# Routed experts: up projection with stationary weights, gates at the copy out of PSUM

## The chip, the cores and the metric

One core of a Trainium2 chip runs the whole kernel. The metric is the device time of one execution in microseconds (us), as the median of several executions.

## The reference, cut to what matters

One layer of a decoder trunk: a token mixer of four branches, a layer norm, a mixture of 64 experts with top-6 routing plus a shared expert, and a last layer norm. The change lies in the routed experts:

```python
rows = n_blocks * MOE_BLK                       # MOE_BLK = 128
row_tok = jnp.full((rows,), n_tok, jnp.int32).at[dest].set(tok_sorted)
row_gate = jnp.zeros((rows,), jnp.float32).at[dest].set(gate_sorted)
...
def expert_block(args):
    tok, e = args
    h = xpad[tok]                               # 128 rows of 1024
    return (jax.nn.silu(h @ wg[e]) * (h @ wu[e])) @ wd[e]     # 1024 -> 256 -> 1024

y_rows = lax.map(expert_block, (row_tok.reshape(n_blocks, MOE_BLK), blk_exp)).reshape(rows, d)
routed = jax.ops.segment_sum(y_rows * row_gate[:, None], row_tok, num_segments=n_tok + 1)[:n_tok]
```

All of it is float32, with 1024 tokens.

## The kernel before

After the mixer, the merge and the routing, a hardware loop goes over blocks of 128 rows, two blocks to an iteration, each block with the weights of one expert (3 MB, double buffered, loaded by SyncE's queue). For each block VectorE builds a one-hot matrix (`one_hots`), TensorE turns it into row numbers and gates (`find`), VectorE makes the indices (`rows`), GpSimd gathers the 128 token rows, TensorE transposes them (`turn`), multiplies them with the gate and up weights (`up`), and ScalarE and VectorE form silu(g) * u * row gate (`gated`, `hide`). TensorE transposes this hidden tile, ScalarE copies it out of PSUM, TensorE does the down projection, ScalarE and VectorE copy one half each of the result out of PSUM, and GpSimd scatters it with an add into `acc` in HBM. The body for block b does, on TensorE, in this order: transpose of the hidden tile of b, find of b+3, up of b+1, turn of b+2, down of b. `CREDIT` gives each semaphore the start value that stands for free buffers.

Of the kernel before, what the change touches and what calls it, by code (L numbers as in the profile page):

```python
# [16 lines left out]
ALU, ACT, AX = mybir.AluOpType, mybir.ActivationFunctionType, mybir.AxisListType  # L17

P = 128
D = 1024  # L20
S = 1024
KD = D // P
NT = S // P
HALF = 512
# [1334 lines left out]
def experts(nc, d, c_at, early, work, w_gu, x1d, acc, x1_n, x1_t, scores, scratch, out, sem):  # L1359


    with ExitStack() as ctx:
# [6 lines left out]
        def const(name):  # L1369
# [40 lines left out]
            sem(n) for n in ('s_silu', 's_h', 's_ht', 's_ht_out', 's_down', 's_y', 's_acc_ready'))  # L1410
        acc_in = [sem('acc_in0'), sem('acc_in1')]
        w_gu_in, w_d_in, gathered = ([sem(f'{n}{i}') for i in range(2)] for n in ('w_gu_in', 'w_d_in', 'gathered'))
        oh_ready, idx_done, idx_ready, xt_done, xgt_ready, gu_done, sg_ready, h_ready, ht_done, ht_ready, down_done, \
            y_act, y_dve, scattered, gathers, so_ready = (
                sem(n) for n in ('oh_ready', 'idx_done', 'idx_ready', 'xt_done', 'xgt_ready', 'gu_done', 'sg_ready',
                                 'h_ready', 'ht_done', 'ht_ready', 'down_done', 'y_act', 'y_dve', 'scattered', 'gathers', 'so_ready'))
        scale, shift = sb('ln2_scale', [P, NT]), sb('ln2_shift', [P, NT])
        scale_done, normed, gained = sem('scale_done'), sem('normed'), sem('gained')
        ln_in2, eps_set2, mv_done2, sd_done2, row_done, out_stored, f_order = (
# [2 lines left out]

        CREDIT = ((gu_done, 2), (h_ready, 2), (ht_done, 2), (down_done, 2), (y_act, 1), (y_dve, 1), (xt_done, 1),
                  (ht_ready, 1))

        def trips(eng):

# [110 lines left out]
        def _(pe):  # L1540
# [41 lines left out]
            def up(blk, s, count):  # L1582

                pe.wait_ge(w_gu_in[s], count)
                pe.wait_ge(xgt_ready, blk + 1)
                pe.wait_ge(h_ready, blk + 1)
                for k in range(KD):
                    ins = pe.matmul(bank[s][:, :].rearrange('p (m f) -> p m f', m=2), x_gt[:, s, k, :],  # L1588
                                    w_gu[:, s, :, k, :], start=k == 0, stop=k == KD - 1)
                ins.then_inc(gu_done, 1)  # L1590

            def find(blk, s):
# [46 lines left out]
            def body(b, s, i, ahead1=True, ahead=True):  # L1639


                pe.wait_ge(h_ready, b + 3)
                pe.wait_ge(ht_ready, b + 1)
                for j in range(2):
                    ins = pe.transpose(bank[6][:, j * P:(j + 1) * P],
                                       hidden[:, s, :].rearrange('p (c k) -> p k c', k=2)[:, j, :], ident)
                ins.then_inc(ht_done, 1)
                if ahead:
                    find(b + 3, 1 - s)
                if ahead1:  # L1650
                    up(b + 1, 1 - s, 32 * i + 32 * (s + 1))
                if ahead:
                    turn(b + 2, s, 16 * i + 32)
                pe.wait_ge(w_d_in[s], 16 * i + 16)
                pe.wait_ge(ht_ready, b + 2)
                pe.wait_ge(y_act, b + 1)
                pe.wait_ge(y_dve, b + 1)
                for h in range(2):
                    for j in range(2):
                        ins = pe.matmul(bank[2 + h][:, :], hid_t[:, j, :], w_d[:, s, j, h * HALF:(h + 1) * HALF],  # L1660
                                        start=j == 0, stop=j == 1)
                ins.then_inc(down_done, 1)
            turn(1, 1, 16)
# [6 lines left out]
        @block.scalar  # L1670
        def _(act):
            def turned(blk, s):
                act.wait_ge(xt_done, blk + 2)
                act.wait_ge(gu_done, blk + 1)
                for h in range(2):
                    ins = act.activation(x_gt[:, s, 4 * h:4 * h + 4, :],
                                         bank[4 + h][:, :].rearrange('p (k c) -> p k c', k=4), ACT.Copy)
                ins.then_inc(xgt_ready, 1)

            def gated(blk, s):  # L1680
                act.wait_ge(gu_done, blk + 3)
                act.wait_ge(h_ready, blk + 1)
                act.activation(silu[:, s, :], bank[s][:, 0:FE], ACT.Silu).then_inc(sg_ready, 1)  # L1683

            def shared_gated(t):
                s = t % 2
                act.wait_ge(s_gu_done, t + 1)
                if t >= 2:
                    act.wait_ge(s_h, t - 1)
                act.activation(silu[:, s, :], bank[s][:, 0:FE], ACT.Silu)  # L1690
                act.activation(u_sb[:, s, :], bank[s][:, FE:2 * FE], ACT.Copy).then_inc(s_silu, 1)
            shared_gated(0)
            for t in range(NT):
                s = t % 2
                act.wait_ge(s_ht, t + 1)
                if t:
                    act.wait_ge(s_down, t)
                act.activation(hid_t[:, :, :], bank[4][:, 0:2 * P].rearrange('p (j c) -> p j c', j=2), ACT.Copy
                               ).then_inc(s_ht_out, 1)
                if t + 1 < NT:  # L1700
                    shared_gated(t + 1)
                else:
                    turned(0, 0)
                    gated(0, 0)
                if t == 0:
                    act.wait_ge(scattered, 32)
                if t >= 2:
                    act.wait_ge(acc_in[s], 16 * (t // 2))
                act.activation(s_row[:, s, :], x1_n[:, t, :], ACT.Copy, scale=ALPHA)
                act.wait_ge(s_down, t + 1)  # L1710
                for h in range(2):
                    ins = act.activation(s_acc[:, s, h * HALF:(h + 1) * HALF], bank[2 + h][:, :], ACT.Copy)
                ins.then_inc(s_y, 1)
            n = trips(act)

            def body(b, s, ahead1=True, ahead=True):
                act.wait_ge(ht_done, b + 3)
                act.wait_ge(down_done, b + 2)
                act.activation(hid_t[:, :, :], bank[6][:, 0:2 * P].rearrange('p (j c) -> p j c', j=2), ACT.Copy
                               ).then_inc(ht_ready, 1)  # L1720
                if ahead1:
                    gated(b + 1, 1 - s)
                if ahead:
                    turned(b + 2, s)
                act.wait_ge(down_done, b + 3)
                act.wait_ge(scattered, 16 * b + 16)
                act.activation(y_out[:, s, 0:HALF], bank[2][:, :], ACT.Copy).then_inc(y_act, 1)
            turned(1, 1)
            with act.Fori(0, n) as i:
                for s in range(2):  # L1730
                    body(2 * i + s, s)
            for s in range(2):
                body(2 * n + s, s, ahead1=s == 0, ahead=False)
            act.wait_ge(eps_set2, 1)
            for t in range(NT + 1):
                if t < NT:
                    act.wait_ge(mv_done2, t + 1)
                    act.activation(sd[:, t % 2:t % 2 + 1], mv[:, t % 2, 1:2], ACT.Sqrt, bias=eps[:, 0:1]
                                   ).then_inc(sd_done2, 1)
                if t:  # L1740
                    act.wait_ge(scale_done, t)
                    act.activation(rows2[:, t - 1, :], rows2[:, t - 1, :], ACT.Identity, scale=scale[:, t - 1:t],
                                   bias=shift[:, t - 1:t]).then_inc(normed, 1)

        @block.vector
        def _(dve):
# [101 lines left out]
            def rows(blk, s):  # L1848

                dve.wait_ge(idx_done, blk + 1)  # L1850
                if not isinstance(blk, int) or blk >= 2:
                    dve.wait_ge(xt_done, blk)
                    keep_rows(s)
                wait_f(dve.tensor_copy(found[:, s, :], bank[7][:, 8 * s:8 * s + 6]), blk, 1)
                wait_f(dve.scalar_tensor_tensor(idx_f[:, :], found[:, s, 2:3], const('neg_row'), found[:, s, 0:1],
# [10 lines left out]
            def hide(blk, s):  # L1866

                dve.wait_ge(sg_ready, blk + 1)
                dve.wait_ge(ht_done, blk + 1)
                dve.wait_ge(idx_ready, blk + 3)  # L1870
                dve.scalar_tensor_tensor(hidden[:, s, :], bank[s][:, FE:2 * FE], row_gate[:, 2 + s:3 + s], silu[:, s, :],  # L1871
                                         ALU.mult, ALU.mult).then_inc(h_ready, 1)
                dve.wait_ge(scattered, 16 * blk + 16)
                dve.tensor_copy(idx_out[:, s:s + 1], idx_kept[:, s:s + 1]).then_inc(so_ready, 1)

            def body(b, s, ahead1=True, ahead=True):
                if ahead:
                    rows(b + 3, 1 - s)
                elif ahead1:
                    keep_rows(1 - s).then_inc(idx_ready, 1)  # L1880
                if ahead1:
                    hide(b + 1, 1 - s)
# [1 line left out]
                    one_hots(b + 4, s)  # L1884
                dve.wait_ge(down_done, b + 3)
                dve.wait_ge(scattered, 16 * b + 16)
                dve.tensor_copy(y_out[:, s, HALF:D], bank[3][:, :]).then_inc(y_dve, 1)  # L1887
            one_hots(0, 0)
            one_hots(1, 1)
            rows(0, 0)  # L1890
# [80 lines left out]
```

## Time and profile before

| | us |
|---|---|
| median of 3 executions | 2496.18 |
| lowest, highest | 2492.4, 2507.52 |
| profiled execution, its own time | 2503.28 |
| its span in the trace | 2501.2 |
| TensorE matmul busy (PE) | 2313.7 (93%) |
| VectorE busy (DVE) | 970.4 (39%) |
| ScalarE busy (ACT) | 522.6 (21%) |
| GpSimd busy (POOL) | 502.0 (20%) |

From 1500 to 2400 us, which lies within the loop over the blocks, the DMA engines are about 94% busy and move 313 GB/s. The mean granted clock of TensorE over the span is 0.962 of full speed.

In the rows of the profile, PE is TensorE's matmul and PEld its weight load, which overlaps the matmul before it. A float32 matmul of the program is two instructions (passes) in the trace, a transpose is one. `e_bank` is PSUM in this stage; `work` names the buffers of weights, gathered rows and results.

### The profile page before, as it was taken

What the parts mean: (1) busy time and instruction counts of PE and PEld (TensorE: products, weight loads), DVE (VectorE), ACT (ScalarE), POOL (GpSimd) and SP (SyncE); (2) the same over time, 40 slices, a digit from 0 to 9 for tenths busy, and PEclk for the clock granted to TensorE, in tenths of its full rate; (3) what the DMA queues carried; (4) which work ended last, traced back from release to release, by engine and by line L of the source; (5) the groups of instructions that cost most, each with busy time, mean ns of one, the idle gap of its engine ahead of it and who ended that gap; (6) DMA issues with size and microseconds to landing.
All of it is one profiled execution on the core that took longest, in us unless ns stands there. A gap on an engine that the chain in (4) does not pass through costs nothing. (4 is left out here: it accounts for less than half of the span.)

```text
span 2501.2 us, 28818 instructions
## 1 busy us (share of the span) xinstructions
PE 2313.7 (93%) x9137; PEld 1439.8 (58%) x9138; DVE 970.4 (39%) x2280; ACT 522.6 (21%) x1085; POOL 502.0 (20%) x346
## 2 busy tenths in 40 slices
PE   7999999999999999689998999999999999999991
PEld 6887777677766666477454444444444444444440
DVE  2884524430555555386336122222222222222225
ACT  2112213331223333210112211111111111111112
POOL 2442222222221100011002312112122122121113
PEclk8999999999999999899998999999999999999995
DMA  5123112115211100376311489999999999999985
GB/s 165 44 84 97 39 51 64 53 43 137 80 60 49 32 15 17 115 231 224 116 51 50 179 292 323 318 306 317 301 312 322 291 312 329 307 317 314 309 279 167
DMA packets 167837, 444.55 MB, mean 178 GB/s; under 512 B 18992, under 2 KB 88913, under 8 KB 138448
## 3 DMA queue, kind: packets, MB, share of 16 engines
q1 hardware_dynamic: 131792, 330.53, 37.1%
q0 software_dynamic: 26752, 96.21, 15.6%
q10 hardware_dynamic: 9216, 16.78, 1.8%
q8 instruction: 49, 0.80, 0.1%
q14 instruction: 28, 0.23, 0.0%
HBM read 367.45 MB, written 75.50 MB: 177 GB/s over the span
## 5 line engine op out<-in xcount | busy, mean ns | idle before, releaser
L1588 PE MATMUL e_bank<-work 128*128 128x512 f32 x1216 | 566.5, 621 | 6.4 <-issue 1.8
L1588 PEld LDWEIGHTS e_bank<-work 128*128 128x128 f32 x1216 | 234.4, 198 | 282.1 <-issue 277.0
L522 PE MATMUL a_bank<-x_hi,w_hi 128*128 128x512 f32 x928 | 379.1, 409 | 9.2 <-DVE x_lo L882 9.2
L522 PE MATMUL a_bank<-x_hi,w_lo 128*128 128x512 f32 x928 | 366.2, 395 | 0.0
L522 PE MATMUL a_bank<-x_lo,w_hi 128*128 128x512 f32 x928 | 365.9, 394 | 0.0
L1522 POOL DMA_INDIRECT acc<-work,idx_out x76 | 119.7, 1575 | 794.2 <-issue 486.4
L1660 PE MATMUL e_bank<-w_d,hid_t 128*128 128x512 f32 x608 | 274.9, 595 | 1.8 <-DVE work L1887 1.8
L1871 DVE SCALAR_TENSOR_TENSOR hidden<-e_bank,row_gate,silu 128x256 f32<-128x256 f32 x76 | 36.8, 484 | 527.9 <-ACT silu L1683 527.9
L522 PEld LDWEIGHTS a_bank<-x_hi,w_hi 128*128 128x128 f32 x928 | 177.8, 192 | 50.5 <-issue 13.7
L522 PEld LDWEIGHTS a_bank<-x_hi,w_lo 128*128 128x128 f32 x928 | 176.8, 191 | 39.4
L522 PEld LDWEIGHTS a_bank<-x_lo,w_hi 128*128 128x128 f32 x928 | 177.6, 191 | 34.6 <-issue 0.5
L469 POOL CAST w_hi<-w_raw 128x1024 fp32r<-128x1024 f32 x56 | 65.4, 1168 | 552.4 <-PE a_bank L522 552.4
L1660 PEld LDWEIGHTS e_bank<-w_d,hid_t 128*128 128x128 f32 x608 | 110.4, 192 | 112.3 <-issue 112.3
L1683 ACT ACTIVATE silu<-e_bank 128x256 f32<-128x256 f32 x76 | 29.1, 383 | 614.7 <-PE e_bank L1588 614.7
L471 POOL TENSOR_TENSOR w_lo<-w_raw,w_hi 128x1024 fp32r<-128x1024 f32 x56 | 145.1, 2592 | 4.6
L1840 DVE TENSOR_TENSOR one_hot<-e_const,pos 128x1024 bf16 x78 | 95.6, 1225 | 106.4 <-issue 106.4
L1264 PE MATMUL e_bank<-work 128*128 128x512 f32 x256 | 113.1, 600 | 2.1 <-PEq L1087 2.1
L1578 PEld LDWEIGHTS e_bank<-e_const,work 128*128 128x128 f32 x608 | 78.9, 190 | 42.3 <-issue 35.1
L1601 PE MATMUL e_bank<-info,one_hot 128*128 x616 | 67.1, 174 | 38.0 <-DVE one_hot L1840 36.4
L1005 DVE SCALAR_TENSOR_TENSOR reg_s<-a_const,a_bank 128x512 f32<-128x512 f32 (+3 forms) x80 | 34.9, 453 | 164.1 <-PE a_bank L693 164.1
L902 DVE SCALAR_TENSOR_TENSOR reg_b<-reg_b,conv_p 128x1024 f32<-128x1024 f32 x60 | 98.1, 1711 | 0.0
L821 ACT ACTIVATE reg_s<-a_bank 128x512 f32<-128x512 f32 (+3 forms) x128 | 55.9, 437 | 195.7 <-PE a_bank L529 194.8
(314 smaller groups left out, 2697.8 us busy)
## 6 DMA issues: line engine op xcount, KB each, us to landing
work<-in_moe_wg SPq DMA_DIRECT2D x76, 1024.0 KB
work<-in_moe_wu SPq DMA_DIRECT2D x76, 1024.0 KB
w_d<-in_moe_wd SPq DMA_DIRECT2D x76, 1024.0 KB, 7.8
w_raw<-in_w_in SPq DMA_DIRECT2D x54, 512.0 KB, 3.8
gates<-gate_out ACTq DMA_DIRECT2D x64, 256.0 KB, 2.0
g_sb<-gates SPq DMA_DIRECT2D x16, 1024.0 KB, 5.5
work<-in_w_out SPq DMA_DIRECT2D x4, 1024.0 KB, 8.1
late<-in_x SPq DMA_DIRECT2D x8, 512.0 KB, 3.6
```

Source lines behind the costliest of these rows:

```text
L469: pool.tensor_copy(w_hi[:, c % 2, :, :], w_raw[:, c % 2, :, :]).then_inc(w_hi_ready, 1)
L471: pool.tensor_tensor(w_lo[:, c % 2, :, :], w_raw[:, c % 2, :, :], w_hi[:, c % 2, :, :].bitcast(F32), ALU.subtract).then_inc(w_lo_ready, 1)
L522: ins = pe.matmul(bank[h][:, :], w[:, c % 2, k, :], x[:, k, cols], start=(k == 0 and j == 0), stop=(k == KD - 1 and j == 2))
L821: act.activation(out, src, ACT.Copy).then_inc(fill_out, 1)
L902: ins = dve.scalar_tensor_tensor(conv_y[:, c, :], conv_h[:, c, k:k + S], conv_p[:, c, k:k + 1], conv_y[:, c, :], ALU.mult, ALU.add)
L1264: ins = pe.matmul(bank[2 * (t % 2) + h][:, :], merged[:, k, t * P:(t + 1) * P], w_out[:, k, h * HALF:(h + 1) * HALF], start=k == 0, stop=k ...
L1522: pool.indirect_dma_start(out=acc[:, :], out_offset=bass.IndirectOffsetOnAxis(ap=idx_out[:, s:s + 1], axis=0), in_=y_out[:, s, :], in_offs ...
L1578: ins = pe.transpose(bank[4 + k // 4][:, (k % 4) * P:(k % 4 + 1) * P], x_g[:, s, :].rearrange('p (c k) -> p k c', k=KD)[:, k, :], ident)
L1588: ins = pe.matmul(bank[s][:, :].rearrange('p (m f) -> p m f', m=2), x_gt[:, s, k, :], w_gu[:, s, :, k, :], start=k == 0, stop=k == KD - 1)
L1601: ins = pe.matmul(bank[7][:, 8 * s:8 * s + 6], one_hot[:, s, t, :], info[:, t, bass.ds(e, 1), :].rearrange('p a b -> p (a b)'), start=t == ...
L1660: ins = pe.matmul(bank[2 + h][:, :], hid_t[:, j, :], w_d[:, s, j, h * HALF:(h + 1) * HALF], start=j == 0, stop=j == 1)
L1840: dve.tensor_tensor(one_hot[:, s, :, :], bcast(ranks, 1, NT), pos[:, :, bass.ds(e, 1)].broadcast_to([P, NT, P]), ALU.is_equal).then_inc(oh ...
```

## The change

The up projection now takes the weights as the stationary operand, in four groups of 128 columns, and the transposed rows as the moving one, so that the hidden tile comes out with the expert's hidden channels on the partitions. The transposes of the hidden tile, ScalarE's copy of them (`hid_t` within the loop) and their two semaphores go. A gate belongs to a row, which is now on the free axis of the hidden tile, so the gates are applied at the two copies of the down projection's result. The gates and indices kept for a block are now overwritten only after those copies.

```diff
@@ TensorE, up
-                for k in range(KD):
-                    ins = pe.matmul(bank[s][:, :].rearrange('p (m f) -> p m f', m=2), x_gt[:, s, k, :],
-                                    w_gu[:, s, :, k, :], start=k == 0, stop=k == KD - 1)
+                for m in range(2):
+                    for j in range(2):
+                        at = FE * m + P * j
+                        for k in range(KD):
+                            ins = pe.matmul(bank[s][:, at:at + P], w_gu[:, s, m, k, :].rearrange('p (c j) -> p j c', j=2)[:, j, :],
+                                            x_gt[:, s, k, :], start=k == 0, stop=k == KD - 1)
@@ TensorE, body
-                pe.wait_ge(h_ready, b + 3)
-                pe.wait_ge(ht_ready, b + 1)
-                for j in range(2):
-                    ins = pe.transpose(bank[6][:, j * P:(j + 1) * P],
-                                       hidden[:, s, :].rearrange('p (c k) -> p k c', k=2)[:, j, :], ident)
-                ins.then_inc(ht_done, 1)
...
-                pe.wait_ge(ht_ready, b + 2)
+                pe.wait_ge(h_ready, b + 3)
...
-                        ins = pe.matmul(bank[2 + h][:, :], hid_t[:, j, :], w_d[:, s, j, h * HALF:(h + 1) * HALF],
+                        ins = pe.matmul(bank[2 + h][:, :], hidden[:, s, j * P:(j + 1) * P], w_d[:, s, j, h * HALF:(h + 1) * HALF],
@@ ScalarE, body
-                act.wait_ge(ht_done, b + 3)
-                act.wait_ge(down_done, b + 2)
-                act.activation(hid_t[:, :, :], bank[6][:, 0:2 * P].rearrange('p (j c) -> p j c', j=2), ACT.Copy
-                               ).then_inc(ht_ready, 1)
...
-                act.activation(y_out[:, s, 0:HALF], bank[2][:, :], ACT.Copy).then_inc(y_act, 1)
+                act.wait_ge(idx_ready, b + 3)
+                act.activation(y_out[:, s, 0:HALF], bank[2][:, :], ACT.Copy, scale=row_gate[:, 2 + s:3 + s]
+                               ).then_inc(y_act, 1)
@@ VectorE, rows (ahead of keep_rows)
+                    if not isinstance(blk, int):
+                        dve.wait_ge(y_act, blk - 2)
+                        dve.wait_ge(y_dve, blk - 2)
@@ VectorE, hide
-                dve.wait_ge(ht_done, blk + 1)
+                dve.wait_ge(down_done, blk + 1)
+                dve.tensor_tensor(hidden[:, s, :], bank[s][:, FE:2 * FE], silu[:, s, :], ALU.mult).then_inc(h_ready, 1)
                 dve.wait_ge(idx_ready, blk + 3)
-                dve.scalar_tensor_tensor(hidden[:, s, :], bank[s][:, FE:2 * FE], row_gate[:, 2 + s:3 + s], silu[:, s, :],
-                                         ALU.mult, ALU.mult).then_inc(h_ready, 1)
@@ VectorE, body
-                dve.tensor_copy(y_out[:, s, HALF:D], bank[3][:, :]).then_inc(y_dve, 1)
+                dve.tensor_scalar(y_out[:, s, HALF:D], bank[3][:, :], row_gate[:, 2 + s:3 + s], None, ALU.mult
+                                  ).then_inc(y_dve, 1)
```

## Rows read from the trace of the kernel before

**Rows 1.** Groups by line, 1300 to 2450 us: busy us, mean ns | idle before, releaser.

```profile
L1601 PE MATMUL e_bank<-info,one_hot 128*128 x616 | 67.1, 174 | 38.0 <-DVE one_hot L1840 36.4 <-DVE idx L1858 1.1
```

**Rows 2.** Chain of waits, 1780 to 1860 us: start us, us, what.

```profile
1788.71 8.11 DMA acc<-work,idx_out
```

**Rows 3.** Timeline of two stretches: start us, us, engine, line, operation [idle before].

```profile
1800.94 7.11 PE L1588 MATMUL e_bank<-work 128*128 128x512 f32 x16
...
1807.88 1.05 PE L1578 MATMUL e_bank<-e_const,work 128*128 128x128 f32 x8
...
1808.77 3.60 PE L1660 MATMUL e_bank<-w_d,hid_t 128*128 128x512 f32 x8
...
1812.21 0.39 PE L1645 MATMUL e_bank<-e_const,hidden 128*128 128x128 f32 x2
...
1812.99 1.05 PE L1601 MATMUL e_bank<-info,one_hot 128*128 x8 [0.39 <-DVE one_hot L1840]
...
1827.75 8.80 PE L1588 MATMUL e_bank<-work 128*128 128x512 f32 x16
```

More of the change, by code:

```diff
@@ L1412, in experts @@
         w_gu_in, w_d_in, gathered = ([sem(f'{n}{i}') for i in range(2)] for n in ('w_gu_in', 'w_d_in', 'gathered'))
-        oh_ready, idx_done, idx_ready, xt_done, xgt_ready, gu_done, sg_ready, h_ready, ht_done, ht_ready, down_done, \
+        oh_ready, idx_done, idx_ready, xt_done, xgt_ready, gu_done, sg_ready, h_ready, down_done, \
             y_act, y_dve, scattered, gathers, so_ready = (
                 sem(n) for n in ('oh_ready', 'idx_done', 'idx_ready', 'xt_done', 'xgt_ready', 'gu_done', 'sg_ready',
-                                 'h_ready', 'ht_done', 'ht_ready', 'down_done', 'y_act', 'y_dve', 'scattered', 'gathers', 'so_ready'))
+                                 'h_ready', 'down_done', 'y_act', 'y_dve', 'scattered', 'gathers', 'so_ready'))
         scale, shift = sb('ln2_scale', [P, NT]), sb('ln2_shift', [P, NT])
@@ L1421, in experts @@
         block = ctx.enter_context(nc.Block())
-        CREDIT = ((gu_done, 2), (h_ready, 2), (ht_done, 2), (down_done, 2), (y_act, 1), (y_dve, 1), (xt_done, 1),
-                  (ht_ready, 1))
+        CREDIT = ((gu_done, 2), (h_ready, 2), (down_done, 2), (y_act, 1), (y_dve, 1), (xt_done, 1))
         def trips(eng):
@@ L1879, in body @@
                 elif ahead1:
+                    dve.wait_ge(y_act, b + 1)
+                    dve.wait_ge(y_dve, b + 1)
                     keep_rows(1 - s).then_inc(idx_ready, 1)
```

## The prediction

> The change acts in the loop over 76 routed blocks, which takes about 1,015 us, or 13.4 us a block. TensorE sets its pace and works nearly all of that time, with one regular hole: the look-up of the rows (L1601) waits 38.0 us in all, 0.5 us a block, for the one-hot matrix [rows 1]. That matrix is late because VectorE first waits for the scatter-add of two bodies earlier, whose transfer takes 8.11 us in the chain [rows 2]. So there are two limits close together: TensorE's own work, and the ring from scatter to one-hot, look-up, up, turn, down, copy and the next scatter.
>
> What goes: two transposes a block, 0.39 us as shown and 0.22 us at the pace of the turn [rows 3], and ScalarE's copy, which is off the path. The transposes stand just ahead of the look-up that waits, so in a block where the one-hot is late their time only becomes a longer wait; they are no part of the ring.
>
> What changes size: the up projection. Its 16 passes of 512 columns start 6.94 us before the turn; it becomes 64 passes of 128 columns, each with its own weights. The turn is such work: 8 passes in 0.89 us until the down projection starts, 0.111 us each, also from strided weights [rows 3]. 64 of them are 7.12 us, so 0.2 us more a block. This lies on both limits. The gates on the copies change no duration that I can see.
>
> Sum: +0.2 us where the ring binds, about 0 where TensorE does: 0 to +14 us, so 2501 us.
>
> The strongest way to the other side, slower by over 1%: weight loads or the sequencer hold a small pass to 0.125 us, which is 8.0 us an up, +1.06 us a block less 0.22, so +64 us or 2560 us. A half-clock stretch, as in the 8.80 us up [rows 3], becoming rarer would give up to 1.7 us in each such block back; becoming more frequent would cost as much.
>
> I predict 2501 us, 8 times in 10 within 2462 to 2562 us; faster by over 1% 0.17, within 1% 0.53, slower by over 1% 0.30.

## The result, and the profile after

The change made the kernel slower by a little under one per cent.

| | before | changed |
|---|---|---|
| median, us (12 executions each) | 2504.0 | 2523.38 |
| lowest to highest, us | 2492.4 to 2513.78 | 2519.36 to 2533.91 |
| ratio, 95% interval | | 1.0085 [1.0068, 1.0102] |
| span of the profiled execution, us | 2501.2 | 2524.0 |
| first to last up of the block loop, us | 1009.9 | 1032.5 |

The loop over the blocks holds the whole difference: 22.6 of the 22.8 us between the two spans. The groups by line of the changed kernel, 1300 to 2450 us (busy us, mean ns | idle before, releaser):

```profile
L1590 PE MATMUL e_bank<-work 128*128 128x128 f32 x4797 | 594.8, 286 | 7.9 <-issue 1.8 <-ACT work L1672 0.4
L1590 PEld LDWEIGHTS e_bank<-work 128*128 128x128 f32 x4797 | 582.6, 200 | 12.1 <-issue 8.1 <-ACT work L1672 0.2
L1656 PE MATMUL e_bank<-w_d,hidden 128*128 128x512 f32 x584 | 264.7, 596 | 0.0
...
L1603 PE MATMUL e_bank<-info,one_hot 128*128 x616 | 71.4, 174 | 31.4 <-DVE one_hot L1834 30.2 <-DVE idx L1855 1.1
L1885 DVE TENSOR_SCALAR work<-e_bank,row_gate 128x512 f32<-128x512 f32 x73 | 54.6, 748 | 34.4 <-PE e_bank L1656 34.2
L1720 ACT ACTIVATE work<-e_bank,row_gate 128x512 f32<-128x512 f32 x73 | 50.2, 687 | 181.2 <-PE e_bank L1656 181.2
```

The look-up of the rows (`find`, L1603, beside [rows 1]) still waits for the one-hot, 31.4 us instead of 38.0. The up is now 64 passes a block, and its weight loads fill nearly all of its time. The two copies with a gate take 748 and 687 ns; without one they took 687 and 597 ns on average.

The chain of waits of the changed kernel, 1780 to 1860 us, beside [rows 2]:

```profile
1802.38 9.16 DMA acc<-work,idx_out
1813.15 1.24 DVE one_hot L1834
1814.52 1.08 PE e_bank L1603 x8
1815.64 7.78 PE e_bank L1590 x64
1824.30 3.45 PE e_bank L1656 x8
1829.50 8.61 DMA acc<-work,idx_out
```

This is one turn of a ring: scatter at 1802.38, one-hot, look-up, up, (turn,) down, copy, next scatter of the chain at 1829.50. It takes 27.1 us, which is two periods: the chain goes through every second scatter, and it holds one up, not two.

The timeline, beside [rows 3]:

```profile
1814.52 1.08 PE L1603 MATMUL e_bank<-info,one_hot 128*128 x8 [1.24 <-DVE one_hot L1834]
...
1815.64 7.78 PE L1590 MATMUL e_bank<-work 128*128 128x128 f32 x64
...
1823.26 1.04 PE L1577 MATMUL e_bank<-e_const,work 128*128 128x128 f32 x8
...
1824.13 3.60 PE L1656 MATMUL e_bank<-w_d,hidden 128*128 128x512 f32 x8
```

From the start of the up to that of the turn it is 7.62 us (1823.26 - 1815.64), where it was 6.94 us in [rows 3]. The turn and the down are as long as before. In this block TensorE stood idle for 1.24 us ahead of the look-up.

The next table gives means between 1500 and 2400 us, from the starts of the first passes in one trace of each kernel. "Up to turn" takes the blocks in which the granted clock never fell to its lower level (1.2 instead of 2.4 GHz). "Period, full clock" goes from look-up to look-up and takes the periods in which the clock did not fall, nor in the one before. "Period, all" goes from up to up over all blocks. The last column is the time at the lower level within the whole loop. The rows below the second are the experiments, told further down.

```
                                up to turn  period      period     lower level
                                full clock  full clock  all        in the loop
before                          6.942 us    13.253 us   13.431 us  58.0 us
changed                         7.612       13.579      13.633     37.5
changed, adjacent columns       7.219       13.388      13.544     61.4
before, transposes left out     6.942       13.264      13.476     88.7
changed, transposes kept        7.612       13.581      13.630     41.0
before, gates moved             6.942       13.217      13.250     27.3
before, index copy later        6.946       11.724      11.720      3.4
changed, index copy later       7.612       12.415      12.408      3.4
```

An up is 0.67 us longer at full clock, but a period only 0.33 us, half of it. This half depends on the choice of blocks: without the condition on the period before, the growth comes out between 0.24 us (from up to up) and 0.63 us (from turn to turn), and over all blocks it is 0.202 us. The ring itself gives a second reading. Over the 28 (before) and 27 (changed) look-ups in these 900 us that waited for the one-hot at full clock, it took 17.65 and 18.11 us from the landing of the scatter to the next scatter of the ring, with one up in each. A scatter took 8.44 and 8.63 us on average. Half of the whole turn is 13.05 and 13.37 us, 0.32 us more.

These 900 us do not hold all of the 22.6 us. One block at the start of the loop took 23.0 us in the changed kernel's profile and 16.6 us in the other, because its turn waited 7.8 instead of 2.9 us for gathered rows. The profile of the changed kernel with the transposes kept has such a block too (23.6 us), that with adjacent columns has not (16.7 us). Why it comes is not shown.

### The profile page after: what moved, and what is told of

It reads as the page before. It is cut to its first block and busy times, and to the rows that moved or that the text cites. A ratio compares the mean times of both kernels' runs of the same rounds, so it can differ in the third digit from the quotient of the medians.

```text
span 2524.0 us, 35732 instructions
## 1 busy us (share of the span) xinstructions
PE 2338.5 (93%) x12633; PEld 1762.5 (70%) x12634; DVE 972.8 (39%) x2280; ACT 508.7 (20%) x1009; POOL 501.4 (20%) x346
## 5 line engine op out<-in xcount | busy, mean ns | idle before, releaser
L1590 PE MATMUL e_bank<-work 128*128 128x128 f32 x4864 | 602.8, 286 | 7.9 <-issue 1.8
L1590 PEld LDWEIGHTS e_bank<-work 128*128 128x128 f32 x4864 | 590.7, 200 | 12.6 <-issue 8.6
L1656 PE MATMUL e_bank<-w_d,hidden 128*128 128x512 f32 x608 | 275.6, 596 | 1.7 <-DVE work L1885 1.7
L1867 DVE TENSOR_TENSOR hidden<-e_bank,silu 128x256 f32<-128x256 f32 x76 | 32.3, 425 | 558.2 <-ACT silu L1679 558.2
L1656 PEld LDWEIGHTS e_bank<-w_d,hidden 128*128 128x128 f32 x608 | 110.6, 192 | 112.8 <-issue 112.8
L1603 PEld LDWEIGHTS e_bank<-info,one_hot 128*128 128x128 bf16 x616 | 53.5, 96 | 99.1 <-issue 85.2
L1264 PE MATMUL e_bank<-work 128*128 128x512 f32 x256 | 113.1, 600 | 2.1 <-PEq L1087 2.1
L1603 PE MATMUL e_bank<-info,one_hot 128*128 x616 | 71.4, 174 | 31.4 <-DVE one_hot L1834 30.2
```

The source lines that it names most:

```text
L1264: ins = pe.matmul(bank[2 * (t % 2) + h][:, :], merged[:, k, t * P:(t + 1) * P], w_out[:, k, h * HALF:(h + 1) * HALF], start=k == 0, stop=k ...
L1590: ins = pe.matmul(bank[s][:, at:at + P], w_gu[:, s, m, k, :].rearrange('p (c j) -> p j c', j=2)[:, j, :], x_gt[:, s, k, :], start=k == 0, ...
L1603: ins = pe.matmul(bank[7][:, 8 * s:8 * s + 6], one_hot[:, s, t, :], info[:, t, bass.ds(e, 1), :].rearrange('p a b -> p (a b)'), start=t == ...
L1656: ins = pe.matmul(bank[2 + h][:, :], hidden[:, s, j * P:(j + 1) * P], w_d[:, s, j, h * HALF:(h + 1) * HALF], start=j == 0, stop=j == 1)
```

## The experiments

Four kernels ran on one chip beside 26 executions of the kernel before (median 2495.05 us), two more on another beside 7 (2498.08 us). Each ratio is to the kernel before on the same chip. The traces of the kernel before and of the changed kernel are from the first comparison, on executions of 2503.28 and 2526.43 us.

**Adjacent columns as weights.** The up of the changed kernel takes every second column of the weight row, so that channels 2c+j come out in group j. This run takes 128 adjacent ones, which pairs the hidden channels with other rows of the down weights.

```diff
-                            ins = pe.matmul(bank[s][:, at:at + P], w_gu[:, s, m, k, :].rearrange('p (c j) -> p j c', j=2)[:, j, :],
+                            ins = pe.matmul(bank[s][:, at:at + P], w_gu[:, s, m, k, P * j:P * j + P],
```

> The changed kernel with one edit: the up projection takes 128 adjacent columns of a weight row as stationary operand instead of every second one (so hidden channels are paired with other rows of the down weights than in the reference). In the changed kernel the passes of the up start 0.118 us apart, those of the turn 0.109 to 0.111 us. Theory A, the step of two elements between the columns of the weights is what costs: passes 0.110 to 0.112 us apart, an up 0.38 to 0.5 us shorter, and the time 15 us (if the ring of two bodies binds, which holds one up) to 35 us (if TensorE's own work binds) below the changed kernel, so 2489 to 2508 us. Theory B, 0.118 us is what a two-pass float32 matmul of 128 columns costs with its own weights, whatever the address: passes stay at 0.118 us and the time at 2523 us.

Measured: 2514.32 us, ratio to before 1.0076 [1.0053, 1.0099]. What writes and reads the tile of the up, in this kernel, and the same for the changed kernel after it (ns, minimum, median, maximum):

```profile
L1590 PEld LDWEIGHTS e_bank<-work x4864: 186/192/338, 1422.4 to 2448.7; 128*128 128x128 f32 x195
L1590 PE MATMUL e_bank<-work x4864: 272/275/553, 1422.4 to 2448.8; 128*128 128x128 f32 x195
```

```profile
L1590 PEld LDWEIGHTS e_bank<-work x4864: 192/196/336, 1422.2 to 2462.1; 128*128 128x128 f32 x195
L1590 PE MATMUL e_bank<-work x4864: 273/281/553, 1422.3 to 2462.2; 128*128 128x128 f32 x195
```

The starts of the passes lie 0.112 us apart instead of 0.118 us (medians), and the up fell from 7.612 to 7.219 us. Theory A holds: the step of two elements cost 0.39 us an up. The full-clock period fell by 0.19 us, again near half of that. The time came down less than forecast, about 5 us below the run with the transposes kept on the same chip (2519.46 us, told below), whose up is that of the changed kernel. In the profiled executions the time at the lower clock was 61.4 us against 41.0 us, and the mean granted clock of all executions was 0.961 (9 of them) against 0.969 (6), which can account for the rest.

**The removal alone.** The kernel before without the transposes and the copy of them; the down projection takes the hidden tile as it is, so its product is another one than the reference's.

```diff
-                pe.wait_ge(h_ready, b + 3)
-                pe.wait_ge(ht_ready, b + 1)
-                for j in range(2):
-                    ins = pe.transpose(bank[6][:, j * P:(j + 1) * P],
-                                       hidden[:, s, :].rearrange('p (c k) -> p k c', k=2)[:, j, :], ident)
-                ins.then_inc(ht_done, 1)
...
-                        ins = pe.matmul(bank[2 + h][:, :], hid_t[:, j, :], w_d[:, s, j, h * HALF:(h + 1) * HALF],
+                        ins = pe.matmul(bank[2 + h][:, :], hidden[:, s, j * P:(j + 1) * P], w_d[:, s, j, h * HALF:(h + 1) * HALF],
...
-                act.activation(hid_t[:, :, :], bank[6][:, 0:2 * P].rearrange('p (j c) -> p j c', j=2), ACT.Copy
-                               ).then_inc(ht_ready, 1)
```

> The kernel before with the removal alone: no transposes of the hidden tile and no copy of them; the down projection reads the hidden tile untransposed as its weights (another product than the reference's, of the same size); the up projection and the gates are as before. If TensorE's own work sets the period, the transposes are worth 0.22 to 0.39 us a block, so 17 to 30 us less than before. If the ring over scatter and one-hot sets it, in which they have no part, the wait for the one-hot grows by what they took and the time is within 5 us of before.

Measured: 2502.59 us, ratio 1.0007 [0.9984, 1.0031]; the full-clock period was 13.264 us against 13.253 us. Waits of TensorE in this kernel, 1500 to 2400 us (us in total, times, longest):

```profile
PE e_bank L1600 <- DVE one_hot L1829: 39.8, 39, 2.8
```

The same line of the kernel before:

```profile
PE e_bank L1601 <- DVE one_hot L1840: 34.0, 41, 2.1
```

The time is within 5 us of before, as the ring's forecast had it. The recorded wait grew by 5.8 us, 0.09 us a block, and not by the 0.22 to 0.39 us forecast; where the rest of the transposes' time went is not shown. Nor does this run by itself exclude TensorE's own work as the limit, because with the ring opened, as told below, a kernel without the transposes had no shorter stretch beside its up either (3.914 against 3.892 us from the down to the next up).

**The new up with the transposes kept.** The changed kernel with the two transposes back ahead of the look-up, nobody reading them.

```diff
+                pe.wait_ge(h_ready, b + 3)
+                for j in range(2):
+                    pe.transpose(bank[6][:, j * P:(j + 1) * P],
+                                 hidden[:, s, :].rearrange('p (c k) -> p k c', k=2)[:, j, :], ident)
```

> The changed kernel with the two transposes a block put back in their old place ahead of the look-up, their result unused, so that it differs from the kernel before by the up's form and the gates, but pays for the transposes. If TensorE's own work sets the period: 17 to 30 us above the changed kernel, 2540 to 2553 us. If the ring sets it: within 5 us of the changed kernel, the wait for the one-hot shorter by 0.2 to 0.4 us a block. Either way the half-clock time in the loop tells whether the many small passes or the missing transposes changed it (58 us before, 38 us after in the profiled executions).

Measured: 2519.46 us, ratio 1.009 [1.0063, 1.0117], the same as the whole change's 1.0085. The full-clock period is 13.581 us against 13.579 us, and the one-hot is waited for less:

```profile
PE e_bank L1603 <- DVE one_hot L1838: 20.8, 28, 1.9
```

where the changed kernel has

```profile
PE e_bank L1603 <- DVE one_hot L1834: 27.9, 33, 1.5
```

That is 0.1 us a block less, not the 0.2 to 0.4 forecast; the rest did not show as a recorded wait. So the whole slowdown comes with the new up and the moved gates, which this kernel has too, and none was paid back by the missing transposes. The time at the lower clock (41.0 us) is near that of the changed kernel (37.5 us), so the missing transposes did not lower it. What did is open: one profile of each kernel ranges from 27.3 to 88.7 us. Over all executions on this chip the mean granted clock was 0.964 in the kernel before (26), 0.969 in this one (6), and 0.961 with adjacent columns (9), which has as many small passes.

**The gates alone.** The kernel before with the gates moved to the copies (the edits of the diff in `rows`, `hide` and the two bodies).

```diff
-                act.activation(y_out[:, s, 0:HALF], bank[2][:, :], ACT.Copy).then_inc(y_act, 1)
+                act.wait_ge(idx_ready, b + 3)
+                act.activation(y_out[:, s, 0:HALF], bank[2][:, :], ACT.Copy, scale=row_gate[:, 2 + s:3 + s]
+                               ).then_inc(y_act, 1)
...
-                dve.tensor_copy(y_out[:, s, HALF:D], bank[3][:, :]).then_inc(y_dve, 1)
+                dve.tensor_scalar(y_out[:, s, HALF:D], bank[3][:, :], row_gate[:, 2 + s:3 + s], None, ALU.mult
+                                  ).then_inc(y_dve, 1)
```

> The kernel before with the gates alone moved to the copies out of PSUM; up projection and transposes as before. In the changed kernel the copies take 0.06 us (VectorE) and 0.09 us (ScalarE) longer, and the product of silu and u 0.06 us less. If the ring sets the period it grows by at most 0.09 us in two blocks, 3 us in all; if TensorE's own work does, nothing. A rival under which the moved gates were the main cause, through the new wait of VectorE for both copies ahead of keeping the gates, would show most of the 19 us here.

Measured: 2499.16 us, ratio 1.001 [0.9991, 1.0028]. The copies are as long as in the changed kernel (groups by line, 1500 to 2400 us):

```profile
L1893 DVE TENSOR_SCALAR work<-e_bank,row_gate 128x512 f32<-128x512 f32 x68 | 50.8, 747 | 12.1 <-PE e_bank L1660 11.6
L1728 ACT ACTIVATE work<-e_bank,row_gate 128x512 f32<-128x512 f32 x68 | 46.7, 687 | 169.7 <-PE e_bank L1660 169.7
```

The rival, that the moved gates are the main cause, falls. A cost of up to 7 us is not excluded by the interval.

**The ring opened, in both kernels.** Only the order on VectorE changes: the copy of the scatter's indices, which waits for the earlier scatter, goes behind the one-hot.

```diff
                 dve.scalar_tensor_tensor(hidden[:, s, :], bank[s][:, FE:2 * FE], row_gate[:, 2 + s:3 + s], silu[:, s, :],
                                          ALU.mult, ALU.mult).then_inc(h_ready, 1)
+
+            def put_out(blk, s):
                 dve.wait_ge(scattered, 16 * blk + 16)
                 dve.tensor_copy(idx_out[:, s:s + 1], idx_kept[:, s:s + 1]).then_inc(so_ready, 1)
...
                 if ahead:
                     one_hots(b + 4, s)
+                if ahead1:
+                    put_out(b + 1, 1 - s)
...
             one_hots(3, 1)
+            put_out(0, 0)
```

> The kernel before with one move: VectorE copies the scatter's indices (and so waits for the scatter of two bodies earlier) behind the one-hot matrix instead of ahead of it, so that the one-hot and the look-up no longer hang on the scatter. Theory ring: at full clock a period was 13.25 us, of which TensorE's passes are 12.5 us (up 6.94, turn 0.88, down 3.43, two transposes 0.22, look-up about 1.0). With the ring opened TensorE's own work binds: 12.5 to 12.8 us a block and 35 to 60 us less than before. Rival: the wait for the one-hot only stands in for another limit (the transfers, 4.2 MB a block at 313 GB/s): it turns into a wait for weights or gathered rows and the time stays within 10 us of before.

> The changed kernel with the same move of the index copy behind the one-hot matrix. TensorE's passes in a period are 12.9 us (up 7.61, turn 0.88, down 3.43, look-up about 1.0). Theory ring: 12.9 to 13.1 us a block, 35 to 50 us less than the changed kernel; and now the whole difference in TensorE's work counts, 0.67 us more for the up less 0.22 us for the transposes, so that it is 34 us slower than the kernel before with the same move, where in the ring only half of the 0.67 us showed and the transposes counted nothing. Rival, a limit by transfers: both kernels with the move take the same time.

Measured: the kernel before with the move 2378.51 us, ratio 0.9527 [0.9503, 0.9552]; the changed kernel with the move 2433.92 us, 0.9747 [0.9722, 0.9772]. The 1500 to 2300 us of four kernels (us, busy of PE, PEld, DVE, ACT, POOL with instructions, mean granted clock, DMA share, GB/s), first before:

```profile
1500.00:2300.00 800.00, 765.80 (x2501) 388.49 (x2500) 197.72 (x599) 139.77 (x299) 153.47 (x120) 0.97 0.96 314
```

the changed kernel:

```profile
1500.00:2300.00 800.00, 768.41 (x5174) 628.88 (x5173) 195.38 (x588) 125.81 (x233) 151.19 (x118) 0.99 0.95 308
```

before with the move:

```profile
1500.00:2300.00 800.00, 800.00 (x2866) 407.80 (x2865) 220.70 (x685) 159.94 (x342) 173.82 (x136) 1.00 1.02 357
```

the changed kernel with the move:

```profile
1500.00:2300.00 800.00, 793.60 (x5662) 659.11 (x5662) 214.12 (x644) 140.09 (x260) 164.02 (x128) 1.00 1.00 338
```

TensorE no longer waits for the one-hot, its granted clock stays at the full level, and the transfers carry 357 GB/s, so 313 GB/s was no limit. The ring was the limit of both kernels. With it open the whole 0.67 us shows: 12.408 - 11.720 = 0.688 us a block, and 55 us between the two medians. The forecasts missed in size: the gain in the kernel before was 120 us instead of 35 to 60 us, and the distance between the two kernels 55 us instead of 34 us. The periods came out below the 12.5 and 12.9 us forecast, mainly because I counted the look-up at 1.0 us; the distance came out larger because the missing transposes gave nothing back. Two timelines show the look-up; the kernel before with the move:

```profile
1806.45 0.39 PE L1645 MATMUL e_bank<-e_const,hidden 128*128 128x128 f32 x2
...
1806.68 0.34 PE L1601 MATMUL e_bank<-info,one_hot 128*128 x8
```

and the changed kernel with the move:

```profile
1814.92 0.35 PE L1603 MATMUL e_bank<-info,one_hot 128*128 x8
```

In the kernel before, from 1500 to 2400 us, each look-up that came out of a recorded wait took 1.04 to 1.10 us. The other 24 took 0.34 us in the median, though 7 of them took 0.87 to 1.10 us. With the ring open all took 0.34 us, or 0.34 to 0.45 us in the changed kernel. So the wait costs about 0.7 us more than its recorded idle time.

## Why the prediction was right in its range and wrong in several of its steps

The kernel went from 2504.0 to 2523.38 us, a ratio of 1.0085 [1.0068, 1.0102]. The forecast was 2501 us within 2462 to 2562 us, little change most likely, and 0 to 14 us more. Measured were 19.4 us more. That this is so near is in part luck, because two misses of the sum worked against each other.

**The main cause of the outcome.** The up projection of a block takes 7.612 us instead of 6.942 us at full clock, because its 64 small passes start 0.118 us apart. It lies in a ring (scatter, one-hot, look-up of the rows, up, turn, down, copy, scatter) that spans two periods and holds one up, so a period at full clock grew by about half of it, 13.253 to 13.579 us: 0.33 us x 76 = 25 us. The mean period including the stretches at the lower clock grew by 0.202 us only (13.431 to 13.633 us), or 15 us over 76 blocks. In these two profiles TensorE spent 37.5 us of the loop at the lower clock against 58.0 us, which can account for the 9 us between; what steadied the clock is open. One block at the loop's start, in which the turn waited 7.8 instead of 2.9 us for gathered rows, adds 6.4 us. The 15 and the 6.4 us make up nearly all of the 22.6 us by which the profiled loop is longer. Whether other executions have that block is not known. With the transposes of the hidden tile put back into the changed kernel, so that the new up and the moved gates were left of the change, the time was 2519.46 us and the ratio 1.009 [1.0063, 1.0117], the whole slowdown. The moved gates alone gave 1.001 [0.9991, 1.0028], so the up is most or all of it.

**Failed: the size of the up, "0.2 us more a block".** I took the pace of the turn's 8 passes, 0.111 us, for 64 passes, 7.12 us. Measured was 7.612 us. With adjacent instead of every second column as weights, and nothing else changed, the passes came 0.112 us apart and the up took 7.219 us. So 0.39 us of the missing half microsecond is the step of two elements in the weights, and 0.10 us the rest. "Also from strided weights" was the wrong comfort: the turn's weights have a step of eight elements, but its passes are transposes, 0.110 us apart, and their pace did not carry over to matmuls. The Trainium skill, "TensorE: Matmul & The Clock Gate", section "LDWEIGHTS (loading the stationary operand)", gives a load as its number of columns at 1.2 GHz, 0.107 us for 128. If the loads set the pace of the small passes, the adjacent columns agree nearly (0.112 us apart), the changed kernel's 0.118 us do not. The Trainium skill, "SBUF — State Buffer", section "Door 1: The DMA port swizzle", lets float32 be read at steps of up to four elements for free; here a step of two in the weights was not free, and the measurement decides.

**Failed: "this lies on both limits", counted in full for the ring.** The ring has one up in two periods. In the changed kernel's chain of waits it took 27.1 us from one scatter to the next, two periods, and held one up of 7.78 us. The slope at full clock agrees: an up 0.277 us longer (adjacent columns) gave a period 0.135 us longer, and 0.670 us gave 0.326 us, though these two depend on which blocks are taken. The two misses pull against each other, 0.67 instead of 0.2 us but only half of it, which is why the time came out near the range of the sum.

**Failed: "two limits close together".** TensorE's busy share of 93% made it look like the limit. With the ring opened in the kernel before (the index copy behind the one-hot on VectorE) a period at full clock fell from 13.253 to 11.724 us and the time to 2378.51 us, 0.9527 [0.9503, 0.9552] of before. So the ring stood 1.5 us above TensorE's own work, three times the 0.5 us of recorded wait. A look-up behind a wait took 1.04 to 1.10 instead of 0.34 us, which is another 0.5 us on the mean of all blocks; the last half microsecond is not told apart. Over all blocks the fall is 1.7 us (13.431 to 11.720 us), because the clock fell to its lower level less often too.

**Right: the transposes are worth nothing here.** Leaving them out alone measured 1.0007 [0.9984, 1.0031]. For the case that TensorE's own work sets the pace, the prediction set their 0.22 us against 0.2 us for the up and so came to about 0. Both parts were off there. With the ring open the changed kernel's period was 0.688 us longer, the full 0.67 us for the up and nothing returned for the transposes: from the start of the down to the next up it took 3.914 us without them and 3.892 us with them. In the kernel without them the look-up took up to 0.45 instead of 0.34 us, and its weight loads show 37.1 us of issue wait in 800 us. That the transposes had covered the look-up's issue is argued from this, not tested.

**Wrong, but without weight: "the gates on the copies change no duration".** They made the copies 0.06 and 0.09 us longer. The gates moved alone measured 1.001 [0.9991, 1.0028], which leaves room for up to 7 us.

**The rival.** Slower by over 1% was to come from passes 0.125 us apart, an up of 8.0 us. The passes came at 0.118 us, half way there from 0.111 us; on a ring with one up in two periods even 8.0 us would have cost about half of what I priced.

## What to carry to other kernels

When the chain of waits passes through a transfer, count how many periods one turn of the chain spans and what it holds of each engine; a longer or shorter step counts by its share in the turn, and a step outside it counts nothing, whatever the busy share of its engine. Look for the instruction that only carries the wait: here one tiny copy that waited for the scatter stood ahead of the one-hot in VectorE's program, and moving it behind was worth 4.7%, where the two forms of the up are under 1% apart with the ring closed and 2.3% with it open. Price many small matmuls by a series of the same kind (matmul, not transpose) with the same step in the weights.

## What the runs showed of the hardware

- 128-column float32 passes with their own weights start 0.112 us apart when the weight columns are adjacent and 0.118 us when they are every second element; a weight load reads 192 against 196 ns. 512-column passes start 0.429 us apart, so four small passes cost 0.448 or 0.472 us for it.
- A look-up of eight passes with six columns each took 1.04 to 1.10 us right after a wait. In the kernel before with the index copy moved, where nothing was waited for, it took 0.34 us.
- In the six kernels in which TensorE waited for the one-hot, the granted clock was at the lower level for 27 to 89 us of the loop, in one profile of each. Without that wait it was for 3.4 us, in both kernels with the index copy moved.
- The DMA engines, 96% busy at 314 GB/s from 1500 to 2300 us, carried 357 GB/s once the loop ran faster. A high busy share was no sign that they were the limit.
